# A two-layer decoder trunk on eight cores: the stream of x in the down projections, and the order of their first two chunks

### What does this kernel compute?

```
for i in range(2):                                   # layers
    h    = rmsnorm(x, norm1_g);  proj = h @ w_in     # 2048 -> 4352, split among three mixers
    mix  = concat(pooling mixer, gated short convolution, Conformer convolution)
    x    = x + mix @ w_out                           # 2048 -> 2048
    h2   = rmsnorm(x, norm2_g);  up = h2 @ w_up      # 2048 -> 2*5632
    up_c = causal_dwconv(up, width 3)
    act  = silu(up_c[:5632]) * up_c[5632:]
    x    = x + act @ w_down                          # 5632 -> 2048
y = rmsnorm(x, final_norm_g)                         # and the last rows of each convolution's input
```

### What was edited?

Three things. In `x_stream`, the load of dc + 3 is issued after the store of dc as before, but into the place of chunk dc - 1, and what is waited for is the landing of the store of dc - 1; x therefore has four places, and four loads stand ahead of a group. The fourth place lies where `vv` was, which moves into a tile of its own that it shares with `tapm` (the taps of the mixer, not alive at that time). In the tensor program, D0 stops after its slot nf - 2, D1 runs up to its slot nf - 2, then come the last three matmuls of D0 and the last three of D1; and the late products of the last unit stand after 4 slots of D0.

```
-    tapm = sb("tapm", [128, 32, 32], BF16)
+    tapv = sb("tapv", [128, 2 * HC], BF16)
+    tapm = tapv[:, 0:1024].rearrange("p (a b) -> p a b", a=32)
...
-    xD = [hRF[:, 4 * W + k * W:5 * W + k * W] for k in range(3)]
+    xD = [hRF[:, 4 * W + k * W:5 * W + k * W] for k in range(4)]
...
-    vv = hRF[:, 7 * W:7 * W + HC]
+    vv = tapv[:].bitcast(F32)
...
-        return xD[dc % 3]
+        return xD[dc % 4]
...
-                elif dc + 3 < 16:
-                    sp.wait_ge(*x_out[dc].last())
+                elif 0 < dc < 13:
+                    sp.wait_ge(*x_out[dc - 1].last())
                     if norm is not None:
-                        sp.wait_ge(*act_done.at("h", norm, dc))
+                        sp.wait_ge(*act_done.at("h", norm, dc - 1))
                     x_load(phase, dc + 3)
...
-            for dc in range(3):
+            for dc in range(4):
                 x_load(("D", l, 0), dc)
...
-                down(l, part, 0, lambda: late_products(l, part, units[-1]))
-                for dc in range(1, 16):
-                    down(l, part, dc)
+                nf = DOWNS[l][part][1]
+                ps0 = down(l, part, 0, range(4))
+                late_products(l, part, units[-1])
+                down(l, part, 0, range(4, nf - 1), ps0)
+                ps1 = down(l, part, 1, range(nf - 1))
+                down(l, part, 0, (nf - 1,), ps0)
+                down(l, part, 1, (nf - 1,), ps1)
+                for dc in range(2, 16):
+                    down(l, part, dc, range(nf))
```

More of the change, by code:

```diff
@@ L803, in late_products, with down @@
             product("P4", l, f, pair(p7), wq(l, f, 1, 1), T4, False)
-        def down(l, part, dc, middle=None):
+        def down(l, part, dc, steps, ps=None):
             f0, nf = DOWNS[l][part]
             key = ("D", l, part, dc)
-            ps = side_tile(key, dc % 2, (dve_done, ("ev",) + key))
+            if ps is None:
+                ps = side_tile(key, dc % 2, (dve_done, ("ev",) + key))
             order = [c + k for c in down_blocks(l, part) for k in range(4)]
-            for n, k in enumerate(order):
-                if n == 8 and middle is not None:
-                    middle()
+            for n in steps:
+                k = order[n]
                 block = ("D", l, part, dc // 2, k // 4 * 4)
@@ L822, in down @@
                                     start=(n == 0), stop=(n == nf - 1))
-                if dc % 2 and k % 4 == 3 and n < nf - 1:
+                if n == nf - 1:
+                    ins.then_inc(*pe_done.hit(*key))
+                elif dc % 2 and k % 4 == 3:
                     ins.then_inc(*pe_done.hit("chunk", l, part, dc, k - 3))
-            ins.then_inc(*pe_done.hit(*key))
+            return ps
         pe.wait_ge(*dve_done.at("ones"))
@@ L1332, in tap_matrices @@
                     v.wait_ge(*pe_done.at("K", l, i - 1))
-                v.tensor_tensor(out=tapm[:], in0=mask32.unsqueeze(1).to_broadcast([128, 32, 32]),
+                v.tensor_tensor(out=tapm, in0=mask32.unsqueeze(1).to_broadcast([128, 32, 32]),
                                 in1=V("wq", i * 32, 32).unsqueeze(2).to_broadcast([128, 32, 32]), op=MUL).then_inc(*dve_done.hit("tapm", l, i))
```

### Where does the old version spend its time?

One profiled execution on the slowest core, in us unless ns is written; L12 is line 12 of the kernel. 1 busy time (PEld: TensorE's weight loads), 2 busy tenths in 40 slices (PEclk: granted clock), 3 DMA queues, 4 the chain that ended last, 5 costly groups with the idle time before them and its releaser, 6 DMA issues.

```text
span 2982.7 us, 53959 instructions; the slowest of 8 cores (2956.4 to 2982.7 us)
## 1 busy us (share of the span) xinstructions
PE 2892.4 (97%) x20206; PEld 1894.2 (64%) x20206; DVE 1764.2 (59%) x1967; ACT 930.7 (31%) x1502; POOL 552.1 (19%) x646
## 2 busy tenths in 40 slices
PE   5999999999999899999999999999999998999998
PEld 2655555677755577765555555557776556777555
DVE  4876435588853488842258753348887346887213
ACT  4212132354421254431122212315454113444003
POOL 1111111222211222211101111112221122222110
PEclk9999999999999999999999999999999999999999
DMA  9987699988889988868998778998887999876873
GB/s 211 127 130 86 109 178 133 113 80 84 103 151 193 145 83 81 101 106 166 149 144 148 92 83 166 135 143 79 80 77 120 181 190 110 82 76 74 158 143 129
DMA packets 694362, 368.12 MB, mean 123 GB/s; under 512 B 520820, under 2 KB 657388, under 8 KB 692716
## 3 DMA queue, kind: packets, MB, share of 16 engines
q0 software_dynamic: 630304, 191.14, 69.1%
q1 hardware_dynamic: 54480, 164.85, 18.5%
q10 hardware_dynamic: 9324, 8.68, 1.3%
HBM read 470.65 MB, written 74.53 MB: 183 GB/s over the span
## 4 chain that ended last, share of the span: by engine, by line
PE 82%; DMA 11%; DVE 3%; issue 2%; ACT 1%; SPq 1%; POOL 0%; DVEq 0%; ACTq 0%; POOLq 0%
PE ps L761 36%; PE ps L676 20%; PE ps L821 14%; PE ps L891 9%; DMA xres<-sb_hR 7%; PE ps L737 1%; DMA sb_wr<-w_up 1%; DVE sb_ar L1220 1%; DMA sb_ar<-uraw 1%; DMA sb_hR<-xT 1%; PE ps L926 1%; DMA sb_wr<-w_in 1%; DMA sb_ar<-st_cconv 1%; DMA sb_hR<-xres 0%; DVE sb_mix L1526 0%
## 5 line engine op out<-in xcount | busy, mean ns | idle before, releaser
L761 PE MATMUL ps<-sb_big,sb_ws 128*128 128x293 bf16 x5120 | 693.0, 290 | 3.1 <-DVE sb_ws L1268 3.1
L1220 DVE SCALAR_TENSOR_TENSOR sb_ar<-sb_ar,sb_vecs 128x1040 f32<-128x1040 f32 (+1 forms) x752 | 571.0, 822 | 51.2 <-ACT sb_ar L1018 35.4
L761 PEld LDWEIGHTS ps<-sb_big,sb_ws 128*128 128x128 bf16 x5120 | 502.1, 98 | 155.8 <-issue 3.4
L676 PE MATMUL ps<-sb_big,sb_wr 128*128 128x390 bf16 (+6 forms) x3168 | 545.8, 331 | 4.9 <-DVE sb_hR L1230 1.8
L821 PE MATMUL ps<-sb_mix,sb_wr 128*128 128x390 bf16 x3072 | 529.1, 330 | 11.5 <-DVE sb_hR L1230 10.1
L761 PE MATMUL ps<-sb_big,sb_wr 128*128 128x293 bf16 x3840 | 529.6, 290 | 10.1 <-DVE sb_hR L1230 8.6
L612 POOL DMA_DIRECT2D sb_wr<-w_up x336 | 298.0, 891 | 1005.6 <-PE ps L761 769.0
L761 PEld LDWEIGHTS ps<-sb_big,sb_wr 128*128 128x128 bf16 x3840 | 376.5, 98 | 124.9 <-issue 11.0
L676 PEld LDWEIGHTS ps<-sb_big,sb_wr 128*128 128x128 bf16 x3168 | 303.0, 98 | 231.3 <-issue 13.7
L821 PEld LDWEIGHTS ps<-sb_mix,sb_wr 128*128 128x128 bf16 x3072 | 301.1, 98 | 229.3 <-issue 19.2
L1018 ACT ACTIVATE sb_ar<-sb_ar,sb_vecs 128x1040 f32<-128x1040 f32 (+1 forms) x188 | 218.4, 1162 | 295.3 <-DVE sb_ar L1518 226.1
(11 more groups left out here) (112 smaller groups left out, 2058.7 us busy)
## 6 DMA issues: line engine op xcount, KB each, us to landing
sb_wr<-w_up POOLq DMA_DIRECT2D x320, 256.0 KB, 6.8
sb_wr<-w_down POOLq DMA_DIRECT2D x168, 256.0 KB, 7.1
sb_wr<-w_in POOLq DMA_DIRECT2D x68, 512.0 KB, 7.2
xres<-sb_hR SPq DMA_DIRECT2D x56, 585.0 KB, 9.3
sb_hR<-xres SPq DMA_DIRECT2D x52, 585.0 KB, 7.8
sb_wr<-w_out POOLq DMA_DIRECT2D x64, 256.0 KB, 9.4
sb_big<-xres SPq DMA_DIRECT2D x26, 585.0 KB, 7.2
xres<-sb_big SPq DMA_DIRECT2D x24, 585.0 KB, 7.9
```

What stands on the lines that cost most here:

```text
L676: ins = pe.matmul(ps[:, p0:p0 + n], lhsT=wr[:, half * 8 + k, :], rhs=src[:, k, c0:c0 + n], start=(k == 0), stop=(k == 15))
L761: ins = pe.matmul(ps[:, p0:p0 + HC // 2], lhsT=lhsT[:, k, :], rhs=rhs[:, k, c0:c0 + HC // 2], start=start and k == 0, stop=k == 7, skip_gr ...
L1220: v.scalar_tensor_tensor(out=d, in0=ext[:, at[t]:at[t] + dn], scalar=V((wname, t), ci), in1=d, op0=MUL, op1=ADD).then_inc(*dve_done.hit("c ...
```

### How fast was the old version?

| | us |
|---|---|
| median of 3 runs (2978.7 to 3310.3) | 2978.88 |
| the profiled execution, its own time | 2984.29 |
| its span (slowest core, core 0) | 2982.7 |
| spans of the eight cores | 2956.4 to 2982.7 |
| TensorE busy in that span | 2892.4 (97%) |

### What was expected?

TensorE, busy 97% of the span, bounds the kernel, so only its idle time and slow clock can be won: 16.06 + 22.9 - 5.2 = 33.8 us, from 2984.3 to 2950.5; forecast 2951, range 2939 to 2966.

### Faster or slower?

Run time went down by 1.1%.

The changed kernel takes 2945.54 us in the median, against 2978.79 for the kernel before in the same comparison: a ratio of 0.9892 [0.9873, 0.9912], or 33 us less. Compared again, the ratio was 0.9919 [0.9887, 0.995], which is 24 us less, with 15 to 34 inside the interval. Executions in which the cores of one die ran at a lower granted clock are left out of all comparisons. The prediction said 2951, with a sum of 33.8 us.

What follows compares the result with a forecast made beforehand.

Steps and rivals of the forecast that it cites:

- (a): At the start of each down group, D0's last three matmuls stop waiting for the gating: 16.06 us gained in all.
- (b): Late products of the last unit, 12 matmuls earlier in D0: no wait added, last gating 2.0 us earlier.
- (c): D2 waits for D0's banks about 1.3 us in each of four down groups, a cost of 5.2 us.
- Rival 3: In the down groups, the clock falls after D2's wait as after the old one: 13 us more, 2964; chance 0.10.
- (d): SyncE no longer paces the x stream: late-addition waits in (0,0) and behind (1,0) go, 22.9 us on core 0.
- rival 1: DMA engines, not SyncE's order, set the pace of the x stream: (d) gives nothing, 2973.4 us; chance 0.08.
- rival 4: Raw rows stay late behind a store wait, so D15's wait in (0,0) stays: 2963 us; chance 0.10.
- a need of 198: GB/s the DMA engines must move for the same bytes in 14 us less in group (0,0), against 181.
- rival 2: In the down groups, w_down lands late beside more x: 3058 us at a landing of 36 us; chance 0.02.
- an edge of 30 us: Landing time of a w_down block in the down groups beyond which every us is waited for.
- the low end: 2939 us for the whole kernel: D2's wait at nothing (5.2 less) and runs 5.4 us under the profile.

### Why was the prediction right, and where not?

**(a) The interleaving: right.** No matmul waits for the gating in any group on any core, and (1,0) and (1,1) on core 0 fell by 5.1 and 3.7 us, the predicted 3.64 + 2.81 - 1.3 = 5.15 and 3.65 + 1.38 - 1.3 = 3.7. The spare time was 8 us and not 6, since the late products brought the gating forward as (b) said.

**(b) The late products: right**, nothing added.

**(c) D2's wait: right to a tenth of a us.** Four times 1.3 us on every core, at full clock. The row for it was a wait of 1.80 us elsewhere, less 0.50 for the matmuls in between, and the experiment that put more matmuls in between took all four away. Rival 3 falls.

**(d) SyncE's order: right in what goes.** SyncE's waits for stores went from 123.6 to 5.7 us on core 0 and from 114.5 to 9.6 on core 2 (under 40 was said), raw rows are in time, D15 and the products wait for no addition. Rivals 1 and 4 fall. The DMA engines could go faster: core 0 moved 196 GB/s between 850 and 1000, where the kernel before moved 186 and the prediction had worked out a need of 198. But there is little room above it, as the added copies show.

**What was mis-sized: the distance to rival 2.** By the prediction's own signs, matmuls at the down line that wait for w_down are rival 2, and there are such waits, though short ones. The prediction set an edge of 30 us against a landing of 10.4, called the distance threefold, gave rival 2 a chance of 0.02 and added nothing for it. The edge was right (29.4 by the trace); the landing was not. Its median went from 9.4 to 11.1 us over the cores to 15 to 24, one block took 34, and the cores that are hit wait 0.7 to 7.3 us. Group (0,0) on core 0 lasted 168.7 us instead of 165.7. A median was compared with an edge where the slowest of some 400 blocks counts (26 in the 150 us looked at, two such groups, eight cores), and the landing was that of a stream paced by its own stores: once that brake is off, the stream presses on the rest. The Trainium skill, "DMA: Bandwidth & Descriptors", section "Issuing engines are not separate DMA queues", has SyncE's and GpSimd's transfers share the 16 engines and interleave. The halved and the added bytes agree with that: w_down at 8 us or less, 15 to 24, and 24 to 35. The bytes alone don't settle it, though: at the same bytes the old wait for the latest store gave 9.4 to 10.9 us (four places alone).

**What was wrong in the working: that the terms add.** (a) and (d) were summed as if each could be had alone, and rival 1 was priced with (a) in full. The interleaving alone gave 1.0014, for what it gave at the start of (0,0) and (1,0) was waited away at their ends. The sum holds for both together because after (d) nothing downstream absorbs what (a) gives.

**The sum.** 33.8 us were predicted, and the medians show 33.3 in one comparison and the ratio of the other 24. It was taken off the profiled execution, 5.4 us slower than the median of its kernel, so the 2951 lies 5.5 us above the 2945.5 measured. The close agreement of the sum is partly luck: the waits for w_down are missing in it, the slowest core is another one, and only 10.9 us of it (16.06 - 5.2) are common to all cores, with the rest differing from core to core and execution to execution. One slip without weight: 2951 - 5.2 - 5.4 is 2940.4, not the 2939 of the low end.

**Open.** Which core and which block is hit by w_down, how the earlier issue of x delays it at the same bytes, whether three places with the older wait would do, why the halved packets took longer, and whether more places for w_down would free the kernel of it, which was not tried.

### What carries over to other kernels?

A queue that waits for its own latest store runs at the landing time of a store, here with three places as with four. One more buffer paid only when the wait moved to an older store as well; alone it gained 0.2%, which can't be told from nothing. Two waits in series are not two gains: remove the one that sets the pace first, or what the other gives is absorbed. And when a brake on one stream is taken off, look at the slowest landing of the streams beside it, on the slowest core, and not at today's median.

### What was not expected of the hardware?

A doubling of the landing time of 256 KB blocks, from about 10 to about 20 us, came with only 3% more data moved on core 2 (28.13 MB in 150 us before, 28.94 after). At 29.10 MB the four places alone left it at 9.4 us. What differs is when transfers are issued. In both kernels a load and a store of x often go out within a us of each other. But while SyncE waits for its latest store, nothing more of x goes out until that store has landed; now the next pair follows the additions, 10 us apart, with landings of 10.2 and 10.5 us still open. Why that costs the blocks of another queue so much is not shown. Halving the size of the competing packets changed nothing that could be seen.
